# A two-layer encoder: the second layer's modulation summed on VectorE inside written-out dense blocks

**Profile.** The page is one execution under the profiler, slowest core; times in us unless marked ns, Lnnn a source line. Parts: engine busy times, 40 slices in busy tenths (PEclk is TensorE's granted clock), DMA queues, the critical chain, the costliest instruction groups (busy, mean ns, idle before and its releaser), DMA issues.

```text
span 1665.2 us, 20363 instructions
## 1 busy us (share of the span) xinstructions
PE 1603.7 (96%) x7751; PEld 1295.8 (78%) x7752; DVE 1286.3 (77%) x927; ACT 1018.3 (61%) x748; POOL 47.7 (3%) x74
## 2 busy tenths in 40 slices
PE   3999999999999999999999999999999999999998
PEld 1767878886766888888888888888888888888886
DVE  2866654444876688988888898898888888988887
ACT  1445443333436367777777767767768677677774
POOL 1001000000002010000000000000000000000002
PEclk8899999999999999999999999999999999999999
DMA  9778495546569379999999999999999999999994
GB/s 361 236 281 305 168 396 212 196 151 252 179 259 370 154 280 405 381 380 384 388 379 381 377 381 388 377 383 378 384 371 389 375 381 384 378 382 387 378 383 163
DMA packets 162128, 546.92 MB, mean 328 GB/s; under 512 B 10122, under 2 KB 12226, under 8 KB 155938
## 3 DMA queue, kind: packets, MB, share of 16 engines
q1 hardware_dynamic: 154706, 528.01, 83.4%
q10 hardware_dynamic: 4992, 11.59, 2.0%
q0 software_dynamic: 2384, 6.70, 1.3%
HBM read 528.43 MB, written 15.73 MB: 327 GB/s over the span
## 4 chain that ended last, share of the span: by engine, by line
PE 82%; DVE 7%; DMA 6%; issue 2%; ACT 2%; POOL 0%; SPq 0%; DVEq 0%; POOLq 0%; ACTq 0%
PE ps L1785 25%; PE ps L1787 25%; PE ps L1786 25%; DMA weights<-in_ada_w_dram 3%; DVE weights_lo L1073 3%; PE ps L1757 2%; DMA weights<-in_ffn_w_up_dram 2%; DVE raw_lo L1401 2%; PE ps L2087 2%; ACT raw_hi L888 1%; DVE tmp L1176 1%; DMA raw<-in_moe_w_down_dram 1%; PE ps L1866 1%; PE ps L1839 1%; PE ps L1851 0%
## 5 line engine op out<-in xcount | busy, mean ns | idle before, releaser
L1401 DVE TENSOR_TENSOR raw_lo<-raw,raw_hi 128x4096 fp32r<-128x4096 f32 x188 | 830.8, 4425 | 135.2 <-ACT raw_hi L888 132.6
L888 ACT ACTIVATE raw_hi<-raw 128x4096 fp32r<-128x4096 f32 x188 | 683.4, 3635 | 211.6 <-PE ps L1787 198.7
L1785 PE MATMUL ps<-raw_hi,hT_hi 128*128 128x512 f32 x1008 | 395.7, 393 | 2.0 <-DVE hT_lo L1616 1.3
L1787 PE MATMUL ps<-raw_hi,hT_lo 128*128 128x512 f32 x1008 | 392.6, 389 | 0.0
L1786 PE MATMUL ps<-raw_lo,hT_hi 128*128 128x512 f32 x1008 | 392.2, 389 | 0.0
L1785 PEld LDWEIGHTS ps<-raw_hi,hT_hi 128*128 128x128 f32 x1008 | 189.3, 188 | 40.8 <-DVE hT_lo L1616 1.5
L1787 PEld LDWEIGHTS ps<-raw_hi,hT_lo 128*128 128x128 f32 x1008 | 189.2, 188 | 39.7
L1786 PEld LDWEIGHTS ps<-raw_lo,hT_hi 128*128 128x128 f32 x1008 | 189.4, 188 | 38.2
L1785 PE MATMUL ps<-raw_hi,m_actT_hi 128*128 128x512 f32 x504 | 197.0, 391 | 0.0
L1787 PE MATMUL ps<-raw_hi,m_actT_lo 128*128 128x512 f32 x504 | 196.4, 390 | 0.0
L1786 PE MATMUL ps<-raw_lo,m_actT_hi 128*128 128x512 f32 x504 | 196.1, 389 | 0.0
(11 more groups left out here) (224 smaller groups left out, 1310.5 us busy)
## 6 DMA issues: line engine op xcount, KB each, us to landing
raw<-in_moe_w_gate_dram SPq DMA_DIRECT2D x126, 1024.0 KB, 6.7
raw<-in_moe_w_up_dram SPq DMA_DIRECT2D x126, 1024.0 KB, 8.9
raw<-in_moe_w_down_dram SPq DMA_DIRECT2D x126, 1024.0 KB, 8.0
weights<-in_ada_w_dram SPq DMA_DIRECT2D x24, 2048.0 KB, 9.8
weights<-in_w_in_dram SPq DMA_DIRECT2D x8, 2048.0 KB, 12.4
weights<-in_ffn_w_gate_dram SPq DMA_DIRECT2D x14, 1024.0 KB, 5.8
weights<-in_ffn_w_up_dram SPq DMA_DIRECT2D x14, 1024.0 KB, 8.2
weights<-in_ffn_w_down_dram SPq DMA_DIRECT2D x7, 2048.0 KB, 9.7
```

What stands on the lines that cost most here:

```text
L888: act.activation(raw_hi[HIGH_OF[p]][:], raw[RAW_OF[p]][:], ACT.Copy).then_inc(m_hi, 1)
L1401: dve.tensor_tensor(raw_lo[r][:], raw[r][:], raw_hi[h][:].bitcast(F32), ALU.subtract).then_inc(m_lo, 1)
L1785: pe.matmul(dst, stat_hi, hi, start=start, stop=False, skip_group_check=True)
L1787: return pe.matmul(dst, stat_lo, hi, start=False, stop=stop, skip_group_check=True)
```

**Timings so far.**

| what | before |
|---|---|
| median of 3 runs | 1668.7 us (1665.11 to 1669.21) |
| the profiled execution: time, span | 1667.07 us, 1665.2 us |
| PE busy | 1603.7 us (96%) |
| DVE busy | 1286.3 us (77%) |
| ACT busy | 1018.3 us (61%) |
| DMA, whole span | 546.92 MB, 328 GB/s |
| mean granted TensorE clock | 0.991 |

**Task.**

```python
for layer in range(2):
    mod = silu(c) @ ada_w[layer] + ada_b[layer]      # 1 x 1024 by 1024 x 6144, float32
    sh_m, sc_m, g_m, sh_f, sc_f, g_f = split(mod, 6)
    h = rms_norm(x, mix_g[layer]) * (1 + sc_m) + sh_m
    x = x + g_m * token_mixer(h, ...)                # w_in, two kinds of attention, w_out
    h = rms_norm(x, ffn_g[layer]) * (1 + sc_f) + sh_f
    # layer 0: dense SwiGLU, width 3584; layer 1: top 2 of 8 experts
    x = x + g_f * (swiglu(h, ...) if layer == 0 else moe_swiglu(h, ...))
return rms_norm(x, final_g)                          # 256 tokens x 1024
```

**Modification.** For layer 1, no chunk of `ada_w` goes through the ring or TensorE any more. SyncE loads `ada_w[1]` in 48 items of 128 rows by 1024 columns (512 KB) into three row buffers; VectorE multiplies each item by its column of silu(c) and adds it to an accumulator of 128 x 1024, eight items to a sum; TensorE then adds the 128 partitions of a finished accumulator with a stationary tile of ones, two matmuls a sum, six sums in all. Ten items are done in each of blocks 1 to 4 and eight in block 5, at four places among the units. The three rounds of `mod_round` stand in blocks 3, 5 and 6. The dense blocks are written out one by one on all four engines, the transposed activations of blocks 1 to 6 lie in one PSUM bank (`one_bank`), so that a transpose waits for the low half before it, and the last unit's `turned` comes before a weight part in place of behind it. The first three buffers of the experts now wait for splits of layer 1's projections.

```diff
-ADA_LATER = [[(layer, n) for n in range(ADA_FIRST, ADA_CHUNKS)] for layer in range(DEPTH)]
+ADA_LATER = [[(0, n) for n in range(ADA_FIRST, ADA_CHUNKS)], []]
-ADA_DENSE = [(1, n) for n in range(ADA_FIRST)]
-ADA_DENSE_SLOT = [0, 1, 2, 1]
+ROW_BUFFERS = 3
+ROW_ITEMS = 6 * KD
+ITEMS_OF_BLOCK = 10
+ITEMS_AT = ((0, 1), (2,), (3, 4, 5), (6, 7, 8, 9))
...
+        def row_item(m):
+            i = m // KD
+            return i // 2, i % 2, m % KD, xn[:, i % 2, :]
+        def items_of(b):
+            return range(ITEMS_OF_BLOCK * (b - 1), min(ITEMS_OF_BLOCK * b, ROW_ITEMS))
...
# SyncE
-                with sp.Fori(0, NB) as j:
+                def row(m):
+                    r, h, kk, _ = row_item(m)
+                    if m == 0:
+                        sp.wait_ge(tr_lo, TURNS * 3)
+                    if m >= ROW_BUFFERS:
+                        sp.wait_ge(rows_summed, m - ROW_BUFFERS + 1)
+                    at = 2 * D * r + D * h
+                    sp.dma_start(row_buf[m % ROW_BUFFERS][:], ada_w[1, kk * P:kk * P + P, at:at + D]).then_inc(
+                        row_loaded[m % ROW_BUFFERS], 16)
+                for b in range(NB):
+                    rows = items_of(b - 1) if b >= 2 else range(0)
                     for c in range(2):
...
+                    for m in rows[:ROW_BUFFERS]:
+                        row(m)
...
+                    sp.dma_start(W[:, 2, :].rearrange("p (k n) -> p k n", n=D), down_v[0, b]).then_inc(w_loaded[2], 16)
+                    for m in rows[ROW_BUFFERS:]:
+                        row(m)
...
-                if r < 2:
-                    sp.wait_ge(ada_used, 2 * ADA_CHUNKS)
-                elif r == 2:
-                    sp.wait_ge(hi_done, OUT_BASE[1] + 4)
-                    sp.wait_ge(lo_done, OUT_BASE[1] + 4)
+                if r < 3:
+                    split = (OUT_BASE[1] + 4, OUT_BASE[1], OUT_BASE[1] + 2)[r]
+                    sp.wait_ge(hi_done, split)
+                    sp.wait_ge(lo_done, split)
...
# VectorE
             def mod_round(layer, r):
-                dve.wait_ge(ada_used, ADA_CHUNKS * layer + 4 * r + 4)
+                if layer:
+                    dve.wait_ge(acc_ps, 2 * r + 2)
+                else:
+                    dve.wait_ge(ada_used, 4 * r + 4)
...
+            def sum_row(m):
+                r, h, kk, acc = row_item(m)
+                dve.wait_ge(row_loaded[m % ROW_BUFFERS], 16 * (m // ROW_BUFFERS) + 16)
+                if kk == 0:
+                    if m // KD >= 2:
+                        dve.wait_ge(acc_ps, m // KD - 1)
+                    s = dve.tensor_scalar(acc, row_buf[m % ROW_BUFFERS][:], vcols[:, kk:kk + 1], None, ALU.mult)
+                else:
+                    dve.wait_ge(rows_summed, m)
+                    s = dve.scalar_tensor_tensor(out=acc, in0=row_buf[m % ROW_BUFFERS][:], scalar=vcols[:, kk:kk + 1],
+                                                 in1=acc, op0=ALU.mult, op1=ALU.add)
+                s.then_inc(rows_summed, 1)
...
                 def after(b):
-                    turned(b, nu - 2, False)
+                    turned(b, nu - 2, b > 0)
                     part(b + 1, 0)
                     gated(b, nu - 1)
+                    turned(b, nu - 1, b > 0)
                     part(b + 1, 1)
-                    turned(b, nu - 1, False)
...
                 def before_last_units(b, one_bank):
                     part(b, 4)
                     part(b, 5)
+                    if b in (3, 5, 6):
+                        mod_round(1, (3, 5, 6).index(b))
                     gated(b, 0)
-                    for i in range(1, nu - 1):
-                        turned(b, i - 1, one_bank)
-                        gated(b, i)
+                    rows_at(b, 0)
+                    turned(b, 0, one_bank)
+                    rows_at(b, 1)
+                    gated(b, 1)
+                    rows_at(b, 2)
+                    turned(b, 1, one_bank)
+                    gated(b, 2)
+                    rows_at(b, 3)
...
-                with dve.Fori(0, NB - 2) as j:
-                    before_last_units(j + 1, False)
-                    after(j + 1)
+                for b in range(1, NB - 1):
+                    before_last_units(b, True)
+                    after(b)
...
# TensorE
+            def sum_over_rows(i):
+                r, h, _, acc = row_item(KD * i)
+                if r:
+                    pe.wait_ge(mod_ready, 3 + r)
+                pe.wait_ge(rows_summed, KD * (i + 1))
+                for g in range(2):
+                    at = 32 * (2 * h + g)
+                    mm = pe.matmul(ps[at:at + 32, 7, :], ones[:, 0:32], acc[:, 512 * g:512 * g + 512],
+                                   start=True, stop=True)
+                mm.then_inc(acc_ps, 1)
...
                 def one(b):
                     gate_up(0, range(KD), b, False)
+                    if b == 2:
+                        sum_over_rows(0)
...
                     gate_up(3, low_k, b, is_first)
-                    turn(2, b, False)
+                    turn(2, b, b > 0)
+                    if 2 <= b < NB - 1:
+                        sum_over_rows(b - 1)
...
                     down(2, (1,), b, is_first)
+                    if b == NB - 2:
+                        sum_over_rows(b)
...
                 def last():
-                    ada_chunk(*ADA_DENSE[0], 7)
...
-                    ada_chunk(*ADA_DENSE[1], 7)
...
-                    ada_chunk(*ADA_DENSE[2], 7)
...
-                    ada_chunk(*ADA_DENSE[3], 7)
```

More of the change, by code:

```diff
@@ L175, in mixer @@
             put(("ada", of, n), (at + IN_CHUNKS + 1 + i) % RING, ("ada", ADA_CHUNKS * of + n + 1))
-        put(("out", layer, 1), RING - 1, ("split", OUT_BASE[layer] + 4))
+        put(("out", layer, 1), 0 if layer else RING - 1, ("split", OUT_BASE[layer] + 4))
     for n in range(ADA_FIRST):
@@ L185, in plan_ring @@
         holder[c] = ("split", FF_BASE[0] + PARTS * (NB - 1) + 2 * c + 2)
-    for (of, n), slot in zip(ADA_DENSE, ADA_DENSE_SLOT):
-        put(("ada", of, n), slot, ("ada", ADA_CHUNKS * of + n + 1))
     mixer(1, 0)
@@ L234, in build @@
         gate = place("gate", [P, 2, D], F32, at)
+        at_gate = at
         xs_rows = place("xs_rows", [P, D], F32, at)
@@ L260, in build @@
         pick = place("pick", [P, NT, P], F32, at_pick)
+        row_buf = [place(f"ada_row{i}", [P, D], F32, to) for i, to in enumerate((at + 8192, at + 12288, at_gate))]
         ident = place("ident", [P, P], F32)
@@ L347, in build @@
         consts_loaded, late_loaded, steps_loaded = sem("consts_loaded"), sem("late_loaded"), sem("steps_loaded")
+        row_loaded = [sem(f"row_loaded{i}") for i in range(ROW_BUFFERS)]
+        rows_summed, acc_ps = sem("rows_summed"), sem("acc_ps")
         bias_loaded, table_ready = sem("bias_loaded"), sem("table_ready")
@@ L527, in dense @@
                 gate_v, up_v, down_v = dense_v
-                with sp.Fori(0, NB) as j:
+                def row(m):
[9 more added lines that the diff above has]
+                    rows = items_of(b - 1) if b >= 2 else range(0)
                     for c in range(2):
-                        value = j * PARTS + (FF_BASE[0] - PARTS + 2 * c + 2)
+                        value = b * PARTS + (FF_BASE[0] - PARTS + 2 * c + 2)
                         sp.wait_ge(hi_done, value)
@@ L534, in dense @@
                         for g, view in enumerate((gate_v, up_v)):
[L535 to L538, removed]
+                            sp.dma_start(dst[:, :, g, :], view[0, b, :, 4 * c:4 * c + 4, :]).then_inc(w_loaded[c], 16)
+                    for m in rows[:ROW_BUFFERS]:
+                        row(m)
+                    value = b * PARTS + FF_BASE[0]
                     sp.wait_ge(hi_done, value)
                     sp.wait_ge(lo_done, value)
-                    src = down_v[0, bass.ds(j, 1), :, :, :]
-                    sp.dma_start(W[:, 2, :].rearrange("p (k n) -> p k n", n=D),
-                                 src.rearrange("b p k n -> p (b k) n")).then_inc(w_loaded[2], 16)
+                    sp.dma_start(W[:, 2, :].rearrange("p (k n) -> p k n", n=D), down_v[0, b]).then_inc(w_loaded[2], 16)
+                    for m in rows[ROW_BUFFERS:]:
+                        row(m)
             def load_gate_up(e, n, p):
@@ L621, in _ @@
             dense()
-            ada(ADA_DENSE)
             mixer(1)
@@ L680, in spread_gate @@
                 r, done = 1 + which, (gate_mix, gate_ff)[which]
-                pool.wait_ge(mod_ready, 3 * layer + r + 1)
+                pool.wait_ge(mod_ready, 6 if layer else r + 1)
+                if layer and which:
+                    pool.wait_ge(x_ffn, 2 * NT)
                 for h in range(2):
@@ L873, in dense @@
                               fing[:].unsqueeze(1).broadcast_to([P, MAX_OVER + 1, D])).then_inc(rows_filled, 16)
-                with act.Fori(0, NB - 2) as j:
-                    before_last_units(j + 1, False)
-                    after(j + 1)
```

(42 more changed lines are left out.)

**Effect.** The edit cost 3.0% of the run time.

| what | before | after |
|---|---|---|
| median | 1665.11 us (5 runs, 1664.14 to 1669.21) | 1714.54 us (5 runs, 1712.33 to 1723.19) |
| ratio, 95% interval | | 1.0301 (1.0285 to 1.0317): slower |
| span of the profiled execution | 1665.2 us | 1721.4 us |
| PE busy | 1603.7 us (96%) | 1609.4 us (93%) |
| DVE busy | 1286.3 us (77%) | 1342.3 us (78%) |

What follows compares the result with a forecast made beforehand. The prediction took TensorE to bound both stages touched. Attention -11, last dense block -7.5, summing matmuls +3 and lower clock +0.5 gave -15 us, so 1653.7 us, with a range of 1646 to 1665.

Steps and rivals of the forecast that it cites:

- The transfers of a row into three buffers may hold VectorE for a few tenths of a us a block.: Dense blocks: row loads hold VectorE a few tenths of a us a block; the earlier last low half gives back as much.
- 340 GB/s wanted and 364 GB/s shown: Dense blocks: row loads of 5.2 MB a block raise the DMA's 210 GB/s to about 340, below attention's 364.
- The way to slower that the prediction named: Late rows delay low halves 4 us in each of five blocks, clock halves in parts of attention: about 1677 us; slower, chance 0.06.
- mostly fit: VectorE in dense blocks: 48 products and sums, 1.2 us each, 12 us a block, mostly go into gaps such as 5.24 us.
- A middle dense block takes 39.4 us.: Middle dense blocks: a block was said to take 39.4 us, with TensorE busy 39.42 of 40 us.
- The last dense block, 7.5 us less: Last dense block: TensorE loses four modulation chunks, 7.5 us less.
- 3 us back for the sums: TensorE: six new pairs of summing matmuls cost an estimated 3 us, about 0.5 us a pair.
- Attention, 11 us less: Second layer's attention: without eight chunks, six later steps save 1.25 us each, the first two about 1.9 each: 11 us.
- The prediction priced this at 0.5 us: Attention: a less dense TensorE may meet a lower clock, for which 0.5 us was added.
- 4.5 us without a gap: Attention: VectorE works 4.5 us without a gap from 517.07 us, so a step can fall from 5.75 to about 4.5 us.

**Why the prediction was wrong.**

The prediction expected 15 us less; the kernel takes 49 us more, 1714.5 against 1665.1 us, ratio 1.0301 (1.0285 to 1.0317). The main cause: the rows that VectorE sums arrive late. VectorE works in a fixed order in which the sums stand ahead of the activations' low halves that TensorE needs. It stood 80.6 us waiting for rows, and TensorE stopped for 46.7 us in five dense blocks. Two moves, the first three rows of a block issued ahead of the next block's gate and up weights and the fill of the experts' rows moved to attention, brought the end of the dense stage from 538.1 to 507.1 us. With 45 of the 48 row loads left out on top of that and all 48 sums kept, it came, in one execution, at 479.3 us, 4.4 us earlier than before the change (483.7).

- **"The transfers of a row into three buffers may hold VectorE for a few tenths of a us a block."** This is the step that failed. Measured: 80.6 us in five blocks. It was set beside an average, 340 GB/s wanted and 364 GB/s shown, and the average says nothing here. The buffers are full while nothing is summed; then ten rows are wanted in quick order (VectorE summed ten within 18 us where no load held it up), the first ones behind 4 MB of weights, the fourth only once the first has been summed. The diff showed all of that: in SyncE's loop the rows stand behind the weight loads, and each waits for `rows_summed` of three items before.
- **The fill of the experts' rows was overlooked.** It is 8.4 MB on ScalarE's queue, started behind block 0, where little waited for the DMA before the change (share 0.94 in that window, gate loads 19.9 us from issue to landing, and TensorE idle 1.8 of 40 us). With the fill moved to attention alone the kernel took 1700.4 us, and the stop in block 1 fell from 22.8 to 5.6 us.
- **The way to slower that the prediction named was the right one, priced too low.** It gave rows behind weight loads, 4 us in each of five blocks, and halved clock in attention, 1677 us in all. The stops were 22.8 us in block 1 and 4.9 to 6.7 us in the others, with slow matmuls behind each (some 40 in all, next start 0.43 us on in place of 0.23, an estimated 8 us). Being slower at all stood at a chance of 0.06.
- **The sums "mostly fit" into VectorE's gaps.** Right. With the rows always present VectorE was busy 32.9 of 40 us and TensorE 39.4 of 40. A sum took 1.28 us, estimated 1.2.
- **"A middle dense block takes 39.4 us."** Wrong: that was TensorE's busy time in a 40 us window. A block took 34.6 us. The sum didn't use it, but it hid how short the time is in which the rows have to come.
- **The last dense block, 7.5 us less, and 3 us back for the sums.** The four chunks were 7.4 us, as forecast. The 3 us were too small: a pair of summing matmuls took 0.98 us and not 0.5, and six pairs are 5.9 us. The prediction took the trace's 16 entries of a chunk for 16 matmuls. The program issues eight (the text on the kernel before has 16 too), and the trace lists each of these float32 matmuls twice, as it does the summing ones (24 entries for twelve):

```profile
277.18 1.05 PE L1951 MATMUL ps<-xn,ones 128*32 128x512 f32 x4
278.16 0.50 PE L1838 MATMUL ps<-weights_hi,hT_hi 128*128 128x512 f32 x1
```

So four entries are one pair, and the pair, at two column positions of the array, took as long as a chunk's group of four matmuls at four positions (half of 1.92 us). That the dense stage without late rows still came out 4.4 us shorter, where the sum has 4.5, is luck: the chunks and sums alone give 1.5 us, and about 3 us come from stops for low halves, 4.1 us in sum before, that are gone, against 1.2 us of new ones. The Trainium skill, "TensorE: Matmul & The Clock Gate", Part 3, section "Measured speedup vs the span model", gives a measured speedup of 2.38 for three column tiles and more for more tiles packed. The trace agrees in kind: 0.49 us a matmul for two column tiles, 0.24 us for four.
- **Attention, 11 us less.** It measured 2.7 us less (49.8 against 52.5 us, to the end of its last values), and the stretch up to the experts 0.3 us. The steps did shorten: from the first scores to the transposes of the first tile's output 30.4 us in place of 37.7. But with the chunks gone TensorE stands idle 2.6 us for the first exponentials and 1.6 and 1.2 us near the end, and the granted clock was 0.81 to 0.85 from 545 to 605 us: the last value products (16 entries of the trace) took 3.5 us where they took 2.6. The prediction priced this at 0.5 us. It also had VectorE's work in a step too short: it counted 4.5 us without a gap from 517.07 us on, as far as its lines reached, but the trace before goes on without a gap to 526.0 us, and the next step's mask starts 5.45 us after the first. With the rows and the fill moved, the attention took 46.7 us, those products 2.0 us: the same gaps do not always bring the lower clock. Holding the clock up with 2 us of filler a step on TensorE kept it at 1.00 from 512 to 575 us and made the kernel slower, 1696.3 against 1688.9 us.
- **The Trainium skill on queues.** "DMA: Bandwidth & Descriptors", section "Issuing engines are not separate DMA queues", says that DMAs of all issuing engines run on the same 16 engines, and that issuing from several saves only issue time. The runs agree: beside the fill on ScalarE's queue SyncE's gate loads took 18.5 us, and 5.8 us with the fill moved away; and the rows on GpSimd's queue gave 1689.2 us against 1688.9 us with the first rows put ahead of the weights in SyncE's, the fill moved in both.

What remains open: how much of the last 20 us of stops is the three buffers and how much the weights that load in the same microseconds; what some 5 us of the time lost in the dense blocks, neither stops nor slow matmuls, are made of; and the 2.1 us that the experts take longer, 1.2 to 2.6 us in every run that did all its row loads and 1.0 us with 45 of them left out.

**What to carry to other kernels.**

Work moved onto a half-idle engine is free only if its data is there when its turn comes: an engine in fixed order hands a late transfer on to all that stands behind it. So price a new stream of loads at its place: what is issued ahead of it, what else fills the DMA just then, and when its buffers come free; a mean of GB/s answers none of these. And before work is taken off the engine that sets the time, ask what will fill it there: an idle gap can bring the lower clock for what comes next, as it did behind the stops here.

**What the runs showed of the hardware.**

- A 512 KB row load took a median of 7.6 us from issue to landing in the dense blocks after the change, and 4.7 us in block 3 with both moves; with three buffers and sums of 1.28 us VectorE waited for rows in both, though the DMA share in the 40 us windows of middle blocks was only 0.69 and 0.76 to 0.79.
- The granted clock in 40 us windows of dense blocks 2 to 5 fell from 1.00 to between 0.91 and 0.96 with a stop of 5 to 7 us about every 44 us; behind the stop in block 2 it was 0.53 for 3.5 us, and matmuls started 0.43 us apart in place of 0.23.
- 128 partitions were added for 1024 columns, float32, by two matmuls with 32 columns of ones in 0.98 us, as long as four such matmuls at four column positions took.
